# Recurrence by tiles of 128 channels with features two tiles ahead; own-token slabs of a step in one batch behind its second feature slab

### What is the reference?

```python
h = rms_norm(x, attn_norm)
q_lat, kv_lat, k_rope_raw, g_mla, u_lru, g_lru, m_mla, m_lru = split(h @ w_in)
y_mla = mla_branch(q_lat, kv_lat, k_rope_raw, g_mla, ...)
# rglru_branch(u_lru, g_lru, ...)
xc = causal_dwconv(u, conv_w, conv_b)                 # 4 taps along the tokens
r = sigmoid(xc by blocks of 128 @ w_rg + b_rg)
i = sigmoid(xc by blocks of 128 @ w_ig + b_ig)
log_a = -8 * r * softplus(-lam)
a, mult = exp(log_a), sqrt(-expm1(2 * log_a))
h_t = a_t * h_(t-1) + mult_t * i_t * xc_t             # scan along the tokens
y_lru = (h * silu(gate)) @ w_o
merged = sigmoid(m_mla) * y_mla + sigmoid(m_lru) * y_lru
x = x + merged @ w_out
x = x + (p @ w_ple) * sigmoid(rms_norm(x, ple_norm) @ w_ple_gate)
return rms_norm(x, final_norm)
```

### What does the change do?

The recurrence is done one tile of 128 channels at a time, in 16 steps for 8. The features of a tile are two slabs of 512 KB (`f`), each half of the contraction for one tile, and they are made two tiles ahead of the gates; the first two tiles' features move ahead of the attention scores. In each step the own-token slabs (`more(3)`, and one `o_lru`) stand in one batch behind the second feature slab. The first three `g_mla` slabs leave the beginning. Eight `m_lru` slabs stand between the last scan and its output. The softplus is computed early, the gating of the scan's output is an operation of its own (`hl`), one more area of 2 x 4 KB a partition takes slabs, and the two halves of `h2` come free behind the two feature slabs of the last tile. The number of matmuls and the bytes stay.

```diff
-    fill = one("g_mla", 3, KD) + do("g_mla_out") + one("g_lru", 0, KD) + do("g_lru_out") + one("m_mla", 0, 4) + do("g_lru_turn") + one("m_mla", 4, KD) + do("m_mla_out")
+    fill = one("g_mla", 0, KD) + do("g_mla_out") + one("g_lru", 0, KD) + do("g_lru_out") + one("m_mla", 0, KD) + do("m_mla_out")
...
-    order = u(8, 0) + u(9, 0) + u(8, 1) + u(9, 1) + one("q", 0, 1) + u(8, 2) + do("x_sum") + one("q", 1, 2) + u(9, 2) + do("x_spread") + one("q", 2, 4) + do("q_out")
-    order += one("g_mla", 0, 1) + u(8, 3) + do("kv_out", 0) + do("q_turn") + one("g_mla", 1, 2) + do("q_sum") + one("g_mla", 2, 3) + u(9, 3) + do("kv_out", 1)
-    order += do("kr") + one("nope", 0, 2) + do("kr_turn") + do("kv_sum") + one("nope", 2, 4) + do("nope_out") + do("kv_spread") + more(2) + do("nope_turn")
-    order += more(1) + do("kv_turn") + more(2) + one("rope", 0, 2) + do("rope_out") + do("wk", 0, 0) + do("wk", 0, 1) + more(2) + do("qa_turn", 0) + more(1) + do("rope_turn") + more(2)
-    for i in range(2):
-        if i:
-            order += do("wk", 1, 0) + do("wk", 1, 1) + more(2) + do("qa_turn", 1) + more(2)
-        order += do("scores", i) + more(3) + do("p_turn", i) + more(2) + do("latent", i) + more(2) + do("wv", i, 0) + do("wv", i, 1) + do("gated", i)
-        order += (more(2) if i == 0 else u(0, 0)) + do("o_turn", i) + more(1)
-
-    for p in range(PAIRS):
-        if p:
-            order += u(p, 0)
-        n = (2, 2, 2, 1) if p < 2 else (2, 2, 1, 0)
-        order += (do("xc", p - 1) if p else []) + more(n[0]) + (one("o_lru", 2 * p - 4, 2 * p - 2) if p > 1 else []) + u(p, 1) + more(n[1])
-        order += (do("gate", p - 1, 0) + do("sig", p - 1, 0) if p else []) + u(p, 2)
-        order += (do("gate", p - 1, 1) + do("sig", p - 1, 1) if p else []) + more(n[2]) + (do("decay", p - 1) if p else []) + u(p, 3)
-        order += (do("scan", p - 1) if p else []) + do("conv", p) + more(n[3])
-    p = PAIRS - 1
-    order += more(2) + one("o_lru", 2 * p - 2, 2 * p) + do("xc", p) + do("gate", p, 0) + do("sig", p, 0) + more(1) + do("gate", p, 1) + do("sig", p, 1) + do("decay", p)
-    order += more(KD) + do("scan", p) + one("o_lru", 2 * p, 2 * p + 2) + do("merge") + one("ple", 0, KP) + do("merge_turn") + do("ple_out")
+    order = u(0, 0) + u(1, 0) + u(0, 1) + u(1, 1) + one("q", 0, 1) + u(0, 2) + do("x_sum") + one("q", 1, 2) + u(1, 2) + do("x_spread") + one("q", 2, 4) + do("q_out")
+    order += u(0, 3) + do("kv_out", 0) + do("q_turn") + u(1, 3) + do("kv_out", 1) + do("q_sum") + do("kr") + do("kv_sum")
+    order += one("nope", 0, 2) + do("kv_spread") + do("kr_turn") + one("nope", 2, 4) + do("nope_out") + f(0, 0) + do("nope_turn") + do("kv_turn") + f(0, 1)
+    order += one("rope", 0, 2) + do("rope_out") + do("wk", 0, 0) + do("wk", 0, 1) + f(1, 0) + do("qa_turn", 0) + do("rope_turn") + f(1, 1)
+
+    order += do("scores", 0) + more(4) + do("p_turn", 0) + more(4) + do("latent", 0) + more(4) + do("wv", 0, 0) + do("wv", 0, 1) + more(4)
+    order += do("wk", 1, 0) + do("gated", 0) + more(1) + do("o_turn", 0) + more(1) + do("wk", 1, 1) + more(2) + do("qa_turn", 1) + more(1)
+    order += do("scores", 1) + more(4) + do("p_turn", 1) + more(3) + do("latent", 1) + do("scale", 0) + do("conv", 0) + more(3)
+    order += do("wv", 1, 0) + do("wv", 1, 1) + do("gated", 1) + do("xc", 0) + more(1) + f(2, 0) + do("o_turn", 1) + do("g_lru_turn")
+
+    for c in range(KD - 4):
+        order += (f(c + 2, 0) if c else []) + do("gate", c) + do("sig", c) + do("scale", c + 1) + do("decay", c) + do("conv", c + 1)
+        order += f(c + 2, 1) + do("scan", c) + do("xc", c + 1) + more(3) + (do("hl", c - 1) + one("o_lru", c - 1, c) if c else [])
+
+    c = KD - 4
+    order += f(c + 2, 0) + do("gate", c) + do("sig", c) + do("scale", c + 1) + more(1) + do("decay", c) + do("conv", c + 1)
+    order += f(c + 2, 1) + do("scan", c) + do("xc", c + 1) + more(1) + do("hl", c - 1) + one("o_lru", c - 1, c)
+    order += do("gate", c + 1) + do("sig", c + 1) + do("scale", c + 2) + more(1) + do("decay", c + 1) + do("conv", c + 2)
+    order += f(c + 3, 0) + do("scan", c + 1) + do("xc", c + 2) + more(1) + do("hl", c) + one("o_lru", c, c + 1)
+    order += do("gate", c + 2) + do("sig", c + 2) + more(1) + do("decay", c + 2) + f(c + 3, 1) + do("scan", c + 2)
+    order += do("scale", c + 3) + do("conv", c + 3) + do("xc", c + 3) + more(3) + do("hl", c + 1) + one("o_lru", c + 1, c + 2)
+    order += do("gate", c + 3) + do("sig", c + 3) + do("hl", c + 2) + one("o_lru", c + 2, c + 3) + do("decay", c + 3) + do("scan", c + 3) + more(KD)
+    order += do("hl", c + 3) + one("o_lru", c + 3, c + 4) + do("merge") + one("ple", 0, KP) + do("merge_turn") + do("ple_out")
...
+    grant(AT_RING, 2 * RING_PLACES, -1)
+    grant(AT_KV + 2 * G, 6, at[("q", 0, 1)], following(("kv_turn", 0, 0)))
+    grant(AT_SGT, 2, at[("f", 1, 1)], following(("g_lru_turn", 0, 0)))
+    grant(AT_KV, 10, at[("wv", 1, 1)])
+    grant(AT_SG, 2, at[("gate", 0, 0)])
+    grant(0, KD // 2, at[("f", KD - 1, 0)])
+    grant(KD // 2 * G, KD // 2, at[("f", KD - 1, 1)])
...
+    recurrence = at[("f", 2, 0)]
     split_slabs = [s for s, key in enumerate(slabs) if key[0] in SPLIT]
     split_no = {slabs[s]: n for n, s in enumerate(split_slabs)}
-    split_due = {}
+    split_due, due = {}, 0
     for n, s in enumerate(split_slabs[AHEAD:], AHEAD):
-        split_due.setdefault(slabs[max(split_slabs[n - AHEAD], s - AHEAD_SLABS)], []).append(n)
-    u_slabs = [s for s in split_slabs if slabs[s][0] == "u"]
+        due = max(due, split_slabs[n - AHEAD], s - (7 if s > recurrence else 4))
+        split_due.setdefault(slabs[due], []).append(n)
...
+        F_BANK = [6, 7] + [c % 2 for c in range(2, KD)]
...
+                if s == 0:
+                    sp.dma_start(xraw[:, 1], xt[:, 1]).then_inc(x_landed[0], 16)
...
-            def decay(p):
-
-                if p == 0:
+            def sigmoids(c):
+                if c:
+                    act.wait_ge(lru_done, c)
+                act.wait_ge(slab_used, used("gate", c, 0))
+                act.activation(rr[:], ps[:, 2], ACT.Sigmoid, bias=vec[:, V_BRG + c:V_BRG + c + 1]).then_inc(ri_ready, 1)
+                act.activation(ii[:], ps[:, 3], ACT.Sigmoid, bias=vec[:, V_BIG + c:V_BIG + c + 1]).then_inc(ri_ready, 1)
+
+            def decay(c):
+
+                if c == 0:
                     act.wait_ge(sp_ready, 1)
-                for t in range(2):
-                    c = 2 * p + t
-                    step(act.activation(mult[:, t], rr[:, t], ACT.Tanh, scale=sp8[:, c:c + 1]), wait=t == 1)
-                for t in range(2):
-                    c = 2 * p + t
-                    step(act.activation(rr[:, t], rr[:, t], ACT.Exp, scale=nsp8[:, c:c + 1]), wait=t == 1)
+                act.wait_ge(ri_ready, 2 * c + 2)
+                step(act.activation(mult[:], rr[:], ACT.Tanh, scale=sp8[:, c:c + 1]))
+                step(act.activation(rr[:], rr[:], ACT.Exp, scale=nsp8[:, c:c + 1]))
                 act.activation(asq[:], rr[:], ACT.Square).then_inc(decay_ready, 1)
...
-            def scan(p):
-                dve.wait_ge(spread_root, p + 1)
+                step(dve.tensor_tensor(rr[:, ::T], rr[:, ::T], kept[:], ALU.mult))
+
+            def scan(c):
+                dve.wait_ge(spread_root, c + 1)
                 step(dve.tensor_tensor(ii[:], ii[:], mult[:], ALU.mult))
-                for t in range(2):
-                    step(dve.tensor_tensor_scan(ii[:, t], rr[:, t], ii[:, t], 0.0, ALU.mult, ALU.add), wait=t == 1)
-                if p == 0:
-                    dve.wait_ge(y_free, 3)
+                step(dve.tensor_tensor_scan(ii[:], rr[:], ii[:], 0.0, ALU.mult, ALU.add))
+                if c == 0:
                     dve.wait_ge(scored, 8)
-                step(dve.tensor_tensor(hl[:, 2 * p:2 * p + 2], ii[:, :, S - T:], by_tile(sgT[:, 2 * p * T:(2 * p + 2) * T]), ALU.mult))
+                step(dve.tensor_copy(hl[:, c], ii[:, S - T:]))
                 dve.sem_inc(lru_done, 1)
+
+            def gated_output(c):
+                if c == 0:
+                    dve.wait_ge(x_free, 4)
+                dve.tensor_tensor(hl[:, c], hl[:, c], sgT[:, c * T:(c + 1) * T], ALU.mult).then_inc(hl_ready, 1)
...
                     angles()
+                if what == "q_out":
+                    softplus()
+                    tables()
...
-                    softplus()
...
+                elif what == "f":
+                    if j == 0 and i == 2:
                         pe.wait_ge(olat_act, 4)
                         pe.wait_ge(olat_dve, 4)
+                    if j == 0 and i == 3:
                         pe.wait_ge(ostat_ready, 1)
-                    if j == 0 and i == 1:
-                        pe.wait_ge(ostat_ready, 2)
-                    if j == 0 and 2 <= i < PAIRS:
-                        pe.wait_ge(pair_free, i - 1)
-                    for kk in range(4):
-                        k = 4 * j + kk
```

(157 more changed lines are left out.)

146 lines of the change are left out of this document (63 added, 83 removed).

### Where does the old version spend its time?

The page is one execution under the profiler, slowest core; times in us unless marked ns, Lnnn a source line. Parts: engine busy times, 40 slices in busy tenths (PEclk is TensorE's granted clock), DMA queues, the critical chain, the costliest instruction groups (busy, mean ns, idle before and its releaser), DMA issues.

```text
span 691.4 us, 6877 instructions; the slowest of 8 cores (675.7 to 691.4 us)
## 1 busy us (share of the span) xinstructions
PE 618.2 (89%) x2828; PEld 365.3 (53%) x2828; DVE 260.7 (38%) x402; ACT 232.6 (34%) x302; POOL 1.4 (0%) x7
## 2 busy tenths in 40 slices
PE   2998699889797998999999999999999998449994
PEld 2876365346542666466656657475656564214332
DVE  4570714523302221125181553628281635340112
ACT  4550411334002121212551635454552536520011
POOL 0000000000000000000000000000000000000000
PEclk9999798999899999899999999999999999769998
DMA  8939853995559776999859395775757799979991
GB/s 244 297 128 308 309 174 118 320 343 230 220 191 327 273 273 217 316 335 348 312 199 379 131 355 206 264 299 199 256 198 289 257 323 343 375 267 327 357 395 46
DMA packets 32239, 185.78 MB, mean 269 GB/s; under 512 B 3856, under 2 KB 6288, under 8 KB 13264
## 3 DMA queue, kind: packets, MB, share of 16 engines
q1 hardware_dynamic: 31824, 184.16, 76.6%
q10 hardware_dynamic: 384, 1.18, 0.5%
HBM read 184.80 MB, written 0.52 MB: 268 GB/s over the span
## 4 chain that ended last, share of the span: by engine, by line
PE 69%; DMA 12%; DVE 10%; ACT 5%; SPq 2%; issue 1%; DVEq 0%; ACTq 0%
PE ps L945 67%; DMA raw_ring<-in_slab_u 7%; DVE xc L631 3%; DMA raw_ring<-in_slab_g_mla 2%; DMA raw_ring<-in_slab_g_lru 2%; SPq L333 1%; DMA raw_ring<-in_slab_wk 1%; DVE lo_ring L598 1%; PE ps L952 1%; SPq L326 1%; DVE ii L658 1%; ACT xc L401 1%; DVE ud L624 1%; ACT sqx L392 0%; ACT whi L374 0%
## 5 line engine op out<-in xcount | busy, mean ns | idle before, releaser
L945 PE MATMUL ps<-h,whi 128*128 128x512 f32 x640 | 202.7, 398 | 16.0 <-DVE lo_ring L598 14.4
L945 PEld LDWEIGHTS ps<-h,whi 128*128 128x128 f32 x640 | 119.6, 190 | 58.7 <-DVE lo_ring L598 17.0
L945 PE MATMUL ps<-raw_ring,hown 128*64 128x512 f32 (+1 forms) x424 | 102.7, 625 | 7.1 <-DMA raw_ring<-in_slab_g_mla 3.9
L945 PE MATMUL ps<-h,lo_ring 128*128 128x512 f32 x192 | 75.5, 393 | 0.0
L945 PEld LDWEIGHTS ps<-raw_ring,hown 128*64 128x64 f32 x424 | 29.8, 146 | 63.6 <-issue 50.0
L945 PE MATMUL ps<-h,lo_late 128*128 128x512 f32 x128 | 49.8, 389 | 0.0
L641 DVE TENSOR_TENSOR ii<-ii,xc 128x512 f32<-128x512 f32 x16 | 11.1, 692 | 100.4 <-ACT ii L414 100.4
L598 DVE TENSOR_TENSOR lo_ring<-raw_ring,whi 128x1024 fp32r<-128x1024 f32 x24 | 29.3, 1223 | 50.1 <-ACT whi L374 49.5
L413 ACT ACTIVATE rr<-ps,vec 128x512 f32<-128x512 f32 x16 | 11.0, 688 | 93.1 <-PE ps L945 93.1
L374 ACT ACTIVATE whi<-raw_ring 128x1024 fp32r<-128x1024 f32 x24 | 25.2, 1050 | 50.6 <-DMA raw_ring<-in_slab_u 50.6
L945 PEld LDWEIGHTS ps<-h,lo_ring 128*128 128x128 f32 x192 | 36.6, 191 | 8.0
(11 more groups left out here) (235 smaller groups left out, 757.2 us busy)
## 6 DMA issues: line engine op xcount, KB each, us to landing
raw_ring<-in_slab_g_lru SPq DMA_DIRECT2D x16, 1024.0 KB, 11.9
raw_ring<-in_slab_g_mla SPq DMA_DIRECT2D x15, 1024.0 KB, 12.9
raw_ring<-in_slab_u SPq DMA_DIRECT2D x24, 512.0 KB, 8.8
raw_ring<-in_slab_m_mla SPq DMA_DIRECT2D x10, 1024.0 KB, 11.5
raw_ring<-in_slab_o_mla SPq DMA_DIRECT2D x9, 1024.0 KB, 7.5
raw_late<-in_slab_u SPq DMA_DIRECT2D x16, 512.0 KB, 9.7
raw_late<-in_slab_o_lru SPq DMA_DIRECT2D x8, 1024.0 KB, 9.1
raw_ring<-in_slab_m_lru SPq DMA_DIRECT2D x8, 1024.0 KB, 7.4
```

The source lines that it names most:

```text
L945: return pe.matmul(o, l, r, start=start, stop=stop, skip_group_check=True)
```

### What were the times without the change?

| | before |
|---|---|
| time, median of 3 (range) | 692.97 us (691.56 to 693.47) |
| the profiled execution's own time | 693.17 us |
| its span on the slowest core, core 3 | 691.4 us |
| spans of the 8 cores | 675.7 to 691.4 us |
| TensorE busy (matmuls) | 618.2 us, 89% |
| VectorE busy, ScalarE busy | 260.7 us (38%), 232.6 us (34%) |
| read from HBM, mean rate | 184.80 MB, 268 GB/s |

### Faster or slower?

New time over old: 1.0722, so slower.

| | before | after |
|---|---|---|
| time, median of 5 (range) | 692.97 us (690.67 to 693.47) | 741.21 us (741.17 to 763.64) |
| ratio to before, undisturbed runs | | 1.0722 (1.0685 to 1.0759) |
| the profiled execution's own time | 693.17 us | 746.12 us |
| its span on the slowest core | 691.4 us (core 3) | 743.9 us (core 6) |
| spans of the 8 cores | 675.7 to 691.4 us | 731.3 to 743.9 us |

The account below looks back on a forecast made before the run. TensorE was taken as the bound, busy 618.2 of 691.4 us. Gains of 16 (last pair), 7 (early slab) and about 6 us (short waits, softplus) made 29 us; less 7 us for loading left 22 us: 671 us, range 657 to 684 us.

Parts of the forecast that it names:

- a step's work on TensorE, 20 us: Recurrence: a step costs TensorE 54 feature and gate records and 32 own-token records at 0.232 us, 20 us.
- some 17 us, so TensorE should not wait: Recurrence: one tile's chain is about half of the pair's 29 us plus fixed table loads, some 17 us; no TensorE wait.
- The strongest other side: Recurrence: 16 chains with table loads don't fit under 20 us a step; 40 us on top, 711 us; slower given 0.05.
- a wait of 12.8 us for a split slab: Near the beginning: three 1 MB slabs no longer stand ahead of the awaited feature slab; 9 us, of which 7 counted.
- 6 us for shorter waits: Short waits between pairs, and the softplus ahead of the second half of the probabilities, give about 6 us.
- the 13 us that were forecast: Early gains: 7 us at the awaited feature slab and about 6 us from short waits and the softplus.
- The three waits that the prediction named: TensorE waits said to hold 33.5 us: last pair's scan 13.1, its convolution 5.2, early split feature slab 12.8, called largest.
- The 18.3 us of idle time at the last pair: End of the recurrence: with half the width and eight slabs kept for that place, 16 of 18.3 us come back.
- took 7 us off for this: End: last matrices can't be used before they land, their places free about five slabs earlier; 7 us given back.
- its sum: Whole kernel: gains of 29 us, less 7 us for loading the last matrices, leave 22 us, so 671 us.
- time could only come from TensorE's idle time: Whole kernel: the change removes no matmul, so gains come only from TensorE's 73.2 us of idle time.

### Why was the prediction wrong?

**The main cause.** The prediction said 671 us and faster; the time is 741.2 us, 7.2% above before. The cause is a wait that the new order makes: the gating of tile c-1's scan output, 0.22 us of VectorE, stands in VectorE's order behind the scan of tile c, and TensorE's next slab (`o_lru` of tile c-1) needs it. With that operation alone moved up one step, behind the scan of its own tile, the kernel took 678.3 us, 63 us less, and 2.3% under before.

**The step that failed.** The prediction set a step's work on TensorE, 20 us, against the chain of one tile, "some 17 us, so TensorE should not wait". The step's work was sized right: with the gating moved a step is 19.5 us. Wrong was that the whole chain was compared with the whole step. What TensorE waits for is another stretch of work, from the gates of tile c to the gating of tile c-1, 13.8 us, in which VectorE also does 2.3 us of the next tile's convolution and 1.2 us of the split of a slab. This stretch starts behind the gates and is awaited at `o_lru`, and between these two TensorE has 10.7 us of work; the other half of its step, the first feature slab and the gates, stands behind the wait. So the step is 13.8 us plus 10.5 us, 24.3 us, in a closed loop. The question that was missing is for which operation TensorE stops first, and what stands ahead of that operation in its engine's order. The operation's inputs were a step old, so that counting data dependencies alone shows slack of a step.

**The strongest other side.** It named 16 chains with table loads that don't fit into a step, with 2.5 us of wait in each, 711 us. It was nearest to what came. The wait was 3.1 us in the steady steps, and it was paid again in part by the clock: in the 2.5 us after one of them the granted clock was 0.54, about the lower level of 1.2 GHz, and the `o_lru` slab after another took 3.41 us for 1.89 us. The step grew by 4.8 us in all, 19.5 to 24.3 us, and twelve such steps are 58 us. Table loads are a part of the loop: with none left in the recurrence (other functions in place of tanh, exponential and square root) the kernel took 698.8 us. But they aren't the cause by themselves, since with the gating moved they stay and TensorE waits neither for the gates nor for `hl`. The Trainium skill ("ScalarE: Activation LUTs", What ACT_TABLE_LOAD costs) measures a load at about 1283 ns; the trace agrees, at 1.28 us each.

**The gains that were expected.** Early, the prediction counted 7 us for a wait of 12.8 us for a split slab, as three own-token slabs would no longer stand ahead of it, and 6 us for shorter waits. The 7 us did not come: this wait is the time ahead of TensorE's first matmul, where those three slabs never stood in front of it, and it is 11.7 us after the change. TensorE idles 27.8 us in the first 280 us all the same, and idled 38.7 us there before; that this is near the 13 us that were forecast is luck, since nearly all of it came from other waits. (The three waits that the prediction named also add up to 31.1 us and not 33.5 us, and the largest is the 13.1 us at the last pair.)

The 18.3 us of idle time at the last pair went too, but they were not worth 16 us. Taking them away only moves the wait to the slabs of the last matrices: with the gating moved TensorE waits 28.4 us for `out` and `ple_gate`, and with half of their bytes it took 647.3 us for 678.3 us. The prediction took 7 us off for this; 31 us is what the runs show. In the kernel before, the same halving does nothing (0.9991): there TensorE waits for no slab of the last matrices.

So the 678.3 us with the gating moved, which lie in the stated range of 657 to 684 us, don't confirm its sum. The prediction also held that time could only come from TensorE's idle time. With the gating moved the idle time is 71.5 us for 73.2 us, and TensorE's busy time is 605.1 us for 618.2 us, the same number of matmul records at a mean clock of 0.984 for 0.955. After the change as it was the clock goes the other way: core 3 took 737.1 us for 691.4 us, and of these 45.7 us 32.6 us are more idle time and 13.1 us longer busy time (631.3 us for 618.2 us), at a clock of 0.940 for 0.955.

**What sets the end.** From the first load into the places of `h2` to the end of the span it is 145.4 us before, 146.5 us after, 146.9 us with the gating moved (529.7 to 676.6 us), 146.4 us both with `o_lru` behind the feature slab and without table loads. The first of these loads comes 51.4 us later after the change than before, and the span is 52.5 us longer; with the gating moved it comes 16.3 us earlier, and the span is 14.8 us shorter. So nearly all of the difference has come up before that load: the waits delay the last features, and the last features free `h2`. That the loading of what is left then sets the end is shown with the gating moved, by the halved bytes; for the change as it was, it is argued from its waits for `ple_gate` slabs, 14.9 us, and its DMA share of 0.90. While TensorE waits, the DMA doesn't make up for it: over the 320 us before that first load it is at a share of 0.65. That this is because the places come free only with TensorE's slabs follows from the program and wasn't tested.

What the 145.4 us of the kernel before have in common with the others wasn't tested: halving the bytes leaves its time, so there it is TensorE's own path that comes out as long. Why the two lengths agree stays open.

### What carries over to other kernels?

In a software pipeline, follow each wait of the busiest engine to the operation that releases it, and read what stands ahead of that operation in its own engine's order. A small operation on old data, put late in an in-order queue, closes a loop; what counts then is the chain against the work between its start and the wait, not against the step. And idle time of a busy engine near the end is worth its length only if what comes next has landed: ask how long ago the place for it came free.

### What did the runs show of the hardware?

- Waits of TensorE of 3.1 us, one in each 24 us step, were mostly followed by half clock (behind the one that ended at 485.5 us on core 6: 0.54 in 2.5 us, 0.72 in the next 2 us, then 1.00), but not always: on core 3 the wait of 3.12 us that ended at 455.95 us was followed by 1.00, and the slab behind it took 1.94 us. With the gating one place earlier, waits of 2.5 us on core 4 were followed by 0.64 and 0.60 over some 4 us, at 312 and 500 us. With the waits gone the clock is 1.00 in every stretch of 10 us from 310 to 660 us. The Trainium skill ("TensorE: Matmul & The Clock Gate", What's actually happening) says that throttled is the default state and activity releases it; the traces agree in that direction.
- On cores 6 and 7 the mean clock of the kernel after was 0.911 and 0.913, on the others 0.939 or 0.940. It was 0.81 on core 6 from 285 to 410 us and on core 7 from 285 to 400 us, and 1.00 on cores 4 and 5 of the same die from 285 to 300 us. The matmuls were slower there, core 6's waits for `hl` shorter (1.08 us), and the steps 24.3 us all the same: slower matmuls between the gates and `o_lru` only eat the wait, and the 38 records behind it took 10.4 us there, as against 10.5 us where their first slab ran at half clock. What the clock of that stretch was lowered by, the runs don't show. The Trainium skill ("TensorE: Matmul & The Clock Gate", Seeing it yourself) names a third state of 13 of 16 pulses; the trace agrees, with 0.81.
- In the end that the loading sets, with the gating moved, the DMA moves 331 to 345 GB/s in each stretch of 20 us from 560 to 660 us. The Trainium skill ("DMA: Bandwidth & Descriptors", Specifications) has a limit of about 358 GB/s a core from HBM; these stretches stay under it, but single slices of 17.3 us of the kernel before are above, at 375 and 395 GB/s.
